# A banded FFN's three-piece step on four strips of TensorE, with a ring of 20 weight slots

## What was changed

In a three-piece super-step the first three strips read 384 of their piece's 512 columns (192 gate, 192 up), and the fourth strip reads the remaining 64 + 64 of all three pieces in one matmul, through an operand that spans three ring slots. The ring becomes one tensor, so that this operand can be written, and only the last of three pieces signals that they are used. Silu and the product run on 128 rows by 192 columns in place of 96 by 256, and the turn of a band becomes one transpose and four matmuls with the identity. The ring grows from 18 to 20 slots; the room comes from tables that share addresses with activations, and the loads of the spatial gate's tables therefore move from after piece 18 (35 us) to after piece 52, behind a wait for the first FFN's residual; the row sums of these tables move behind the eight steps of v. The masking on GpSimd moves behind the squares of q = 1. The convolution's ScalarE products take slots in xs, x_fm and two other buffers. The diff, cut to its core:

```diff
@@ -47,6 +47,7 @@
 PIECE = SLABS * WIDE
 HALF = WIDE // 2
 Y_WIDE = D_MODEL // STRIPS
+MAIN, REST = 3 * HALF // 4, HALF // 4
 
 FFN_STEPS, SGU_STEPS, CONV_STEPS = 2 * D_FF // WIDE, 2 * SGU_DIM // WIDE, 2 * D_MODEL // WIDE
 FFN_SUPERS = ((0, 1, 2, 3), (4, 5, 6, 7), (8, 9, 10))
@@ -73,9 +74,9 @@
     PIECES += [("in", q, s, half) for steps, _ in sub[SUPERS] for half in range(2) for s in steps]
     PIECES += [("out", q, j) for j in range(N_OUT[q])]
 PLACE = {piece: n for n, piece in enumerate(PIECES)}
-RING = 18
+RING = 20
 X_REST_AFTER = 1
-TABLES_AFTER = 18
+TABLES_AFTER = RING + N_OUT[0] + 2 * N_IN[0] - 1
 
 
 def weight_row(piece):
@@ -89,6 +90,19 @@
 
 def is_wide(phase):
     return phase[1] == 0 or (phase[0] == "in" and phase[1] == 1 and phase[2] < 2)
+
+
+def is_triple(phase):
+    return phase[0] == "in" and not is_wide(phase) and len(SUBS[phase[1]][SUPERS][phase[2]][0]) == 3
+
+
+def used_with(piece):
+
+    if piece[0] == "out":
+        return piece
+    _, q, s, half = piece
+    n = next(n for n, (steps, _) in enumerate(SUBS[q][SUPERS]) if s in steps)
+    return ("in", q, SUBS[q][SUPERS][n][0][-1], half) if is_triple(("in", q, n)) else piece
 
 
 def units_of(phase):
@@ -131,12 +145,12 @@
     for q, sub in enumerate(SUBS):
         found.append(("stat", q))
         if q == 0:
-            found += [("turn", 0, p, side) for p in range(len(FFN_PAIRS)) for side in "AB"][:-2]
-            found += [("rows",), ("turn", 0, 5, "A"), ("turn", 0, 5, "B"), ("back", "A0"), ("back", "A1")]
+            found += [("turn", 0, p, side) for p in range(len(FFN_PAIRS)) for side in "AB"]
+            found += [("back", "A0"), ("back", "A1")]
         elif sub[KIND] == "ffn":
             found += [("turn", q, n, pair) for n, (_, bands) in enumerate(sub[SUPERS]) for pair in pairs(bands)]
         elif sub[KIND] == "sgu":
-            found += [("moment", 0), ("moment", 1)] + [("turn", q, 2, (band,)) for band in M]
+            found += [("rows",), ("moment", 0), ("moment", 1)] + [("turn", q, 2, (band,)) for band in M]
         else:
             found += [("turn", q, 0, pair) for pair in pairs(M)] + [("taps",), ("channels", 0), ("channels", 1)]
     return found
@@ -208,12 +222,11 @@
...
-        sq = sb("sq", [P, KT, SLOTS])
+        sq = sb("sq", [P, KT, SLOTS], at=room)
...
@@ -230,31 +243,35 @@
...
-        mix_a = sb("mix_a", [P, GROUPS, MID], at=tables)
-        sgu_gain = sb("sgu_gain", [P, WIDE], at=causal_at + 4 * (MID + BAND))
-        sgu_shift = sb("sgu_shift", [P, WIDE], at=causal_at + 4 * (MID + BAND + WIDE))
-        tap_act = sb("tap_act", [P, TAP_SLOTS, KT, OWN], at=tables)
+        gates = region(4 * (2 * HALF + 6 * HALF))
+        sgu_gain = sb("sgu_gain", [P, WIDE], at=gates)
+        values = gates + 4 * 2 * HALF
+        mix_a = sb("mix_a", [P, GROUPS, MID], at=values)
+        sgu_shift = sb("sgu_shift", [P, WIDE], at=values + 4 * GROUPS * MID)
-        w_raw = [sb(f"w_raw{slot}", [P, PIECE]) for slot in range(RING)]
+        tap_act_c = sb("tap_act_c", [P, KT, OWN], at=values + 8 * KT * OWN)
+        tap_act_d = sb("tap_act_d", [P, KT, OWN])
+        act_slots = [xs[:, :, MID:MID + OWN], x_fm[:, :, MID:MID + OWN], tap_act_c[:], tap_act_d[:]]
+        assert len(act_slots) == TAP_SLOTS and 12 * KT * OWN <= 4 * 6 * HALF
+        w_raw = sb("w_raw", [P, RING, PIECE])
...
@@ -323,6 +340,12 @@
                 return z_fm[:, kt, tokens(band - 1)]
             return h_fm[:, kt, tokens(band)]
 
+        def gate_width(phase, unit):
+
+            if (phase, unit) == (("in", 0, 5), "B"):
+                return HALF // 2
+            return MAIN if is_triple(phase) else HALF
+
         def pre_column(phase, unit):
 
             if is_wide(phase):
@@ -396,7 +419,7 @@
         tap_added = Signal(sem("tap_added"), SUM_ORDER)
 
         def raw(piece):
-            return w_raw[PLACE[piece] % RING]
+            return w_raw[:, PLACE[piece] % RING]
 
         def loaded(piece):
@@ -451,7 +474,7 @@
 
             def load_slab(j):
                 at = slice(j * WIDE, (j + 1) * WIDE)
-                sp.dma_start(w_raw[0][:, at], weights[weight_row(PIECES[0])][:, at]).then_inc(slab_loaded[j], 16)
+                sp.dma_start(w_raw[:, 0, at], weights[weight_row(PIECES[0])][:, at]).then_inc(slab_loaded[j], 16)
 
             load_x(0)
             load_slab(0)
@@ -460,11 +483,12 @@
                 load_slab(j)
             for n in range(1, len(PIECES)):
                 if n >= RING:
-                    sp.wait_ge(*used.at(PIECES[n - RING]))
-                sp.dma_start(w_raw[n % RING][:], weights[weight_row(PIECES[n])]).then_inc(raw_loaded[n % RING], 16)
+                    sp.wait_ge(*used.at(used_with(PIECES[n - RING])))
+                sp.dma_start(w_raw[:, n % RING], weights[weight_row(PIECES[n])]).then_inc(raw_loaded[n % RING], 16)
                 if n == X_REST_AFTER:
                     load_x(2)
                 if n == TABLES_AFTER:
+                    sp.wait_ge(*x_step.at((0, "B", "x")))
                     sp.dma_start(par[:, O_DW_B:], params[:, O_DW_B:]).then_inc(par_loaded, 16)
                     sp.dma_start(mix_a[:], spatial[:, 0]).then_inc(sgu_loaded, 16)
                     sp.dma_start(causal_a[:], causal[:, 0]).then_inc(sgu_loaded, 16)
@@ -520,6 +544,8 @@
                 tree(at, ((4, "eight", "four"), (2, "four", "two"), (1, "two", "one")), (q, unit))
 
             squares_first()
+            squares(1, "A", A_TOKENS, "A1")
+            squares(1, "B", B_TOKENS, "B")
             pool.wait_ge(sgu_loaded, 16 * SGU_DMAS)
             pool.wait_ge(*const_ready.at("mix_b"))
             pool.tensor_tensor(mix_a[:], mix_a[:], causal_a[:].rearrange("p (o t) -> p o t", o=1).broadcast_to([P, GROUPS, MID]),
@@ -531,9 +557,6 @@
                     ins = pool.tensor_tensor(mix_b[rows, b, hh], spatial_b[rows, b],
                                              causal_b[rows].rearrange("p (o t) -> p o t", o=1).broadcast_to([B_OWN, 2, BAND]), ALU.mult)
                 ins.then_inc(masked.now(f"b{hh}"), 1)
-            pool.wait_ge(*masked.at("b1"))
-            squares(1, "A", A_TOKENS, "A1")
-            squares(1, "B", B_TOKENS, "B")
             for q in range(2, len(SUBS)):
                 for band in SUBS[q - 1][OUT_BANDS]:
                     squares(q, band, tokens(band), band)
@@ -573,8 +592,8 @@
                 if i >= 2:
                     act.wait_ge(*made.at(gated_units[i - 2]))
                 func = ACT.Silu if is_kind(q, "ffn") else ACT.Sigmoid
-                wide = HALF // 2 if (phase, unit) == (("in", 0, 5), "B") else HALF
-                act.activation(gate[rows, i % 2, 0:wide], src[rows, 0:wide], func, scale=scale).then_inc(func_done.now((phase, unit)), 1)
+                wide = gate_width(phase, unit)
+                act.activation(gate[:, i % 2, 0:wide], src[:, 0:wide], func, scale=scale).then_inc(func_done.now((phase, unit)), 1)
 
             def copy_turn(use):
@@ -688,20 +707,18 @@
                 _, q, n = phase
                 i = gated_units.index((phase, unit))
                 scalar_col = col(pre_column(phase, unit))
+                wide = gate_width(phase, unit)
                 if is_wide(phase):
-                    rows = slice(0, P)
-                    wide = HALF // 2 if (phase, unit) == (("in", 0, 5), "B") else HALF
                     to = h_b[:, n % 2, 0:wide] if unit == "B" else h_a[:, n % 2, int(unit[1])]
                     if n >= 2:
                         dve.wait_ge(*turn_done.at(("turn", 0, n - 2, unit[0])))
                 else:
-                    rows = slice(0, BAND * len(SUBS[q][SUPERS][n][0]))
-                    wide, to = HALF, h[rows, banded.index((phase, unit)) % 6]
+                    to = h[:, banded.index((phase, unit)) % 6, 0:wide]
                     if h_turn_before(phase, unit) is not None:
                         dve.wait_ge(*turn_done.at(h_turn_before(phase, unit)))
                 dve.wait_ge(*func_done.at((phase, unit)))
-                dve.scalar_tensor_tensor(out=to, in0=sums(phase, unit)[rows, wide:2 * wide], scalar=pre_inv[rows, scalar_col],
-                                         in1=gate[rows, i % 2, 0:wide], op0=ALU.mult, op1=ALU.mult).then_inc(made.now((phase, unit)), 1)
+                dve.scalar_tensor_tensor(out=to, in0=sums(phase, unit)[:, wide:2 * wide], scalar=pre_inv[:, scalar_col],
+                                         in1=gate[:, i % 2, 0:wide], op0=ALU.mult, op1=ALU.mult).then_inc(made.now((phase, unit)), 1)
 
             def h_turn_before(phase, unit):
@@ -827,6 +844,7 @@
                         else:
                             s = 2 * p + int(unit[1])
                             dve.bn_stats(out=v_stats_a[:, s, :], in_=v_a[:, s, :]).then_inc(v_step.now(("A", s, "stats")), 1)
+                sum_rows()
                 dve.wait_ge(*v_step.at(("A", 3, "stats")))
```

(77 more changed lines are left out.)

## The program it belongs to

```python
def swiglu(h, w_gate, w_up, w_down):           # D_FF = 2816
    return (jax.nn.silu(h @ w_gate) * (h @ w_up)) @ w_down

for i in range(2):
    g = norm_g[i]
    x = x + 0.5 * rms_norm(swiglu(rms_norm(x, g[0]), ...), g[1])
    hn = rms_norm(x, g[2])
    m = sgu_mixer(hn, ...) if i == 0 else conv_mixer(hn, ...)
    x = x + rms_norm(m, g[3])
    x = x + 0.5 * rms_norm(swiglu(rms_norm(x, g[4]), ...), g[5])
# sgu_mixer: gelu, layer norm, a lower triangular 128x128 mix of positions per head group, gate
# conv_mixer: GLU, causal depthwise convolution of width 31, layer norm, swish
```

## Where the time went without the edit

| what | value |
|---|---|
| time, median of 3 runs | 624.06 us |
| profiled execution, slowest core: span | 622.7 us |
| the three runs | 623.01, 747.55 and 624.06 us |
| spans of the eight cores | 618.4 to 622.7 us |
| TensorE busy | 595.9 us (96%) |
| VectorE, ScalarE, GpSimd busy | 98.7, 99.7, 38.5 us |
| chain that ended last | PE 95%, DVE 1%, DMA 1%, ACT 1% |
| bytes read from HBM by one core | 178.19 MB |
| TensorE idle for a weight load | 8.2 us, at the start |
| GpSimd masks the mixing tables | at 78.6 us |
| row sums of the mixing tables on TensorE | 133.7 us |
| third super-step of q = 1 begins | 239.0 us |

### Its profile

The page is one execution under the profiler, slowest core; times in us unless marked ns, Lnnn a source line. Parts: engine busy times, 40 slices in busy tenths (PEclk is TensorE's granted clock), DMA queues, the critical chain, the costliest instruction groups (busy, mean ns, idle before and its releaser), DMA issues.

```text
span 622.7 us, 10932 instructions; the slowest of 8 cores (618.4 to 622.7 us)
## 1 busy us (share of the span) xinstructions
PE 595.9 (96%) x4959; PEld 252.7 (41%) x4959; DVE 98.7 (16%) x232; ACT 99.7 (16%) x222; POOL 38.5 (6%) x72
## 2 busy tenths in 40 slices
PE   4999999999999999999999999999999989779995
PEld 1334343343344433354532354433355434423353
DVE  0000000000005203404100004000002166120002
ACT  1201011020001102121101111101011174411010
POOL 1300010000003100003000002100001200020000
PEclk9999999999999999999999999999999979699998
DMA  8999799997527195799999999999999999379991
GB/s 217 338 343 341 176 320 341 335 343 278 182 88 231 68 303 208 252 309 332 328 343 342 343 335 328 336 335 344 336 342 329 329 337 339 153 272 295 337 359 41
DMA packets 29454, 179.16 MB, mean 288 GB/s; under 512 B 6624, under 2 KB 7008, under 8 KB 8032
## 3 DMA queue, kind: packets, MB, share of 16 engines
q1 hardware_dynamic: 29264, 178.41, 85.8%
q10 hardware_dynamic: 144, 0.05, 0.0%
HBM read 178.19 MB, written 0.26 MB: 287 GB/s over the span
## 4 chain that ended last, share of the span: by engine, by line
PE 95%; DVE 1%; DMA 1%; ACT 1%; issue 1%; SPq 0%; DVEq 0%
PE bank L1087 33%; PE bank L992 17%; PE bank L1145 17%; PE bank L1011 10%; PE bank L977 9%; PE bank L1211 4%; PE bank L1129 1%; DMA w_raw<-weights 1%; PE bank L1221 1%; PE bank L1177 1%; PE bank L1196 0%; PE bank L1027 0%; ACT y L622 0%; PE bank L1168 0%; DVE add_x L796 0%
## 5 line engine op out<-in xcount | busy, mean ns | idle before, releaser
L1087 PE MATMUL bank<-w_raw,xs 128*32 128x512 f32 x1792 | 212.1, 593 | 3.0 <-DVE xs L802 1.5
L992 PE MATMUL bank<-w_raw,xs 128*128 128x512 f32 x240 | 112.2, 617 | 8.2 <-DMA w_raw<-weights 8.2
L1087 PEld LDWEIGHTS bank<-w_raw,xs 128*32 128x32 f32 x1792 | 70.0, 110 | 122.2 <-issue 122.0
L1145 PE MATMUL bank<-w_raw,h_fm 128*32 128x256 f32 x1408 | 79.9, 380 | 0.0
L992 PEld LDWEIGHTS bank<-w_raw,xs 128*128 128x128 f32 x240 | 45.1, 195 | 68.6 <-issue 64.6
L1011 PE MATMUL bank<-w_raw,h_fm 128*64 128x512 f32 (+1 forms) x176 | 59.8, 602 | 0.1
L1145 PEld LDWEIGHTS bank<-w_raw,h_fm 128*32 128x32 f32 x1408 | 45.5, 110 | 30.5 <-issue 2.1
L977 PE MATMUL bank<-w_raw,xs 128*64 128x512 f32 (+1 forms) x256 | 54.8, 571 | 0.0
L577 ACT ACTIVATE gate<-bank,pre_inv 128x256 f32<-128x256 f32 (+2 forms) x44 | 20.8, 472 | 176.3 <-PE bank L1087 97.5
L519 POOL TENSOR_TENSOR sq<-x_fm 128x256 f32<-128x256 f32 (+2 forms) x13 | 12.5, 963 | 444.3 <-DVE x_fm L799 326.3
L1011 PEld LDWEIGHTS bank<-w_raw,h_fm 128*64 128x64 f32 (+1 forms) x176 | 21.6, 163 | 36.2 <-issue 36.2
(11 more groups left out here) (126 smaller groups left out, 244.3 us busy)
## 6 DMA issues: line engine op xcount, KB each, us to landing
w_raw<-weights SPq DMA_DIRECT2D x167, 1024.0 KB, 20.6
w_raw<-weights SPq DMA_DIRECT2D x4, 256.0 KB, 8.1
x_fm<-x_in SPq DMA_DIRECT2D x2, 192.0 KB, 4.0
x_fm<-x_in SPq DMA_DIRECT2D x1, 384.0 KB, 10.7
mix_a<-spatial SPq DMA_DIRECT2D x1, 384.0 KB, 25.8
sgu_gain<-sgu_gain_shift SPq DMA_DIRECT2D x4, 64.0 KB, 3.6
sgu_shift<-sgu_gain_shift SPq DMA_DIRECT2D x4, 64.0 KB, 3.7
out<-x_fm SPq DMA_DIRECT2D x2, 128.0 KB, 2.5
```

The costliest lines, as they stand in the source:

```text
L992: ins = pe.matmul(sums(phase, unit)[:], xs[:, k, A_TOKENS], raw(piece)[:, j * WIDE:(j + 1) * WIDE], start=(k == 0), stop=(k == KT - 1))
L1087: ins = pe.matmul(sums(phase, band)[strip(g), :], xs[:, k, tokens(band)], raw(piece)[:, j * WIDE:(j + 1) * WIDE], start=(k == 0), stop=(k ...
L1145: ins = pe.matmul(sums(phase, band)[strip(g), 0:Y_WIDE], out_operand(q, kt, band), raw(piece)[:, at:at + Y_WIDE], start=(kt == 0), stop=(k ...
```

## Timing with the edit

Change in run time: -1.3%.

The changed kernel takes 616.33 us (median; 614.48 to 617.10 in four runs) where the kernel before takes 624.57 us in the same comparison. The ratio is 0.9871, with a 95% interval of 0.9843 to 0.9899: faster by 1.3%, 8.2 us by the medians. The profiled execution took 616.58 us; its span is 614.8 us on the slowest core and 612.1 us on core 1, where the kernel before has 620.0 us.

The account below looks back on a forecast made before the run. TensorE was taken to bound the kernel wherever the change acts. Shorter groups giving back 13.8 us, less 3.2 us for the transposes, made a net gain of 10.6 us: 613.5 us, range 610.0 to 619.5.

Parts of the forecast that it names:

- Term 1: Eight-step loop of three-piece super-steps: 64 matmul groups at 0.669 us each give back 0.215 us each, 13.8 us in all.
- Term 2: Transposes of a band's product: seven more short records a band at 0.05 us each cost 3.2 us over eight bands.
- The weight stream: Convolution's second half: 4 us spare, TensorE 7 us earlier, two slots give 6 us; wait none or 1 to 2 us.
- Moving the tables: Tables, issued near 207 us, should be masked before the row sums at 239 us; moving them touches no other wait.
- The strongest other side: Fourth strip's read from three slots does not overlap the other strips: a group costs 1.34 us, time 656 us; chance 7%.

## Looking back

### Why the prediction held, and which term was off

The prediction was 613.5 us (610.0 to 619.5), a gain of 10.6 us; measured were 616.33 us and a gain of 7.7 to 8.2 us. The direction, the range and the cause held. One term of the sum, the cost of the new turn, was mis-sized, and the lead of the weight stream was sized too small.

The main cause of the outcome is the difference of two costs on TensorE, both on the chain that sets the end: 64 groups of 384 columns on four strips in place of 512 on three give back 13.6 us, and the new turn (the transposes of a band's product, five operations in place of two, for eight bands) takes 5.95 us of it away. With the old turn put back and all else kept, the kernel took 609.96 us (one run), against 616.33 with the new turn and 624.57 before.

- Term 1, the groups: a group's time was said to be its columns whether three or four strips run, so halfway between the groups of 512 and of 256 columns lies 0.669 us, and 64 x 0.215 = 13.8 us come back. This was right: 13.6 us by the stages of the kernel with the old turn, and 42.8 us busy for 64 groups is 0.669 us each. The Trainium skill, "TensorE: Matmul & The Clock Gate", section "Measured speedup vs the span model", gives the span of packed matmuls as that of one matmul plus about 4 ns for each further tile. By that the fourth strip is nearly free, and the trace agrees: before the change four groups of four strips took 3.57 us and four groups of three strips 3.56 us. With four strips of 384 columns a record of each starts every 322 ns, 2 ns more than twice 384 columns take at 2.4 GHz (320 ns).
- Term 2, the turns: this is the step that failed. It was priced as seven more short records a band at about 0.05 us, 3.2 us in all. Measured is 0.74 us a band, 5.95 us. The transpose of 96 rows takes 0.24 us, the matmul with 96 identity columns 0.31 us for two records, and the three 32-row matmuls 0.46 us for six records: from start to start a record costs 0.155 and 0.077 us. The discount to 0.05 us for overlap and shortness was a guess without a row. The row that was used, 0.15 us busy a record for the old transposes, undiscounted gives 7 x 0.15 = 1.05 us a band and 8.4 us in all, as far off on the other side. Nearest was the chain of the kernel before, where four of them in a row took 0.48 us: 7 x 0.12 = 0.84 us a band, 6.7 us in all.
- The Trainium skill, "TensorEngine Tiling (Array Packing)", section "Instruction Overhead", says that a matmul with one moving column takes as long as one with 60. The trace agrees in kind and not in size. A record of 32 moving columns took 77 ns and one of 96 took 155 ns, so a third of the columns took half the time. Counted twice, as the 322 ns of the 384-column records suggest, 32 columns are 27 ns at 2.4 GHz. The 60 columns of that page are 25 ns at this clock (an estimate). Both are well under the 77 ns measured, which decides.
- The weight stream was expected to lose 7 us of a lead of 4 us to the earlier TensorE and to win back 6 from two more slots, with no wait or one of 1 to 2 us. No wait came, but the sizes were off. The 4 us were read from a load issued at 458 us, which carries an output piece of the convolution; its last input piece was issued at 456.4 us on the slowest core, landed at 483.0 and was read from 491 us, 8 us to spare. On core 1 the lead was 5.7 us before; the memory half of the change alone (ring of 20 slots, tables moved) made it 12.8 us (7.1 won), and the shorter groups with the new turn left 8.2 us of that (4.6 lost). So the lead grew, where it was expected to shrink.
- The two slots guard against a wait; they add nothing beyond that. With the issue of each load held back to 18 pieces, the convolution's last input piece landed at 484.0 us on core 1 and was wanted at 483.9; on core 0 it landed at 486.35 us and TensorE lost 1.7 us. That kernel took 617.91 us (one run).
- Moving the tables was expected to touch nothing. The masks were made by 226.2 us and the row sums of TensorE began at 238.2 us, so nothing waited. With the memory half of the change alone the ratio to the kernel before was 1.0022 (1.0000 to 1.0043), and the stages did not differ.
- The strongest other side, a fourth strip that does not overlap and a time of 656 us, did not come: all four strips cover the same 42.8 us, and with the fourth strip reading one slot in place of three its records took the same 487 ns.

### What to carry to other kernels

When strips run side by side, an empty strip is capacity: share the columns out and price the group by its longest strip. Then price what undoes the new layout record by record, from the nearest measured row, before any discount; here 5 small operations in place of 2 gave back 44% of the gain (5.95 of 13.6 us). When a faster engine drains a prefetch ring, follow one named piece from issue to landing to use, and do it on every core: with the old lead the same piece landed 1.8 us ahead of its use on one core and 1.8 us behind it on another.

### What the runs showed of the hardware

- A moving matmul operand of six runs of 64 floats in three buffers 8 KB apart streamed as fast as two runs of 192 in one buffer: 487 ns a record either way.
- A single-record transpose of 96 rows by 128 columns took 0.24 us when a plain matmul followed it, while the old turns took 0.48 us for four. Why the first costs twice the 0.12 us of one in a row was not tried.
- With about 12 pieces of 1 MB outstanding the sync engine itself was held (core 1, loads held back to 18 pieces): an issue that takes 0.33 us elsewhere took up to 7.6 us at 433 us, when pieces landed 32.8 to 37.6 us after issue. At the 333 GB/s of this stretch a piece takes 3.15 us, so 37.6 us are 12 pieces. The stream was saturated there (DMA share 1.00), so an earlier issue would have queued longer rather than landed earlier; this is argued, no run tried it.
